# Attention stage of a decoder layer on 8 cores: the turned output of odd steps goes ahead of the scores, and two adaLN pieces change places

## The chip, the cores and the metric

The kernel runs on all 8 cores of one Trainium2 chip. No core talks to another: each takes one eighth of the tokens and reads all the weights. The time of a run is that of the slowest core, in microseconds (us). The engines are called PE (TensorE), VectorE (DVE in the rows), ScalarE (ACT), GpSimd (POOL, which here only issues weight loads) and SyncE (SP, which issues other transfers).

## What is computed

One layer of a decoder with adaLN conditioning, for a prompt of 8192 tokens and 128 sampled sequences of 8 tokens, model width 2048:

```python
mod = jnp.dot(jax.nn.silu(c), w_ada) + b_ada
sh1, sc1, g1, sh2, sc2, g2 = jnp.split(mod[:, None, :], 6, axis=-1)
u = layer_norm(x) * (1 + sc1) + sh1
proj = jnp.dot(u, w_in)
q, k, v, glu_a, glu_b, gate_a, gate_b = jnp.split(proj, SPLITS, axis=-1)
...
attn, k_state, v_state = attend(q, k, v, sinks)
glu = glu_a * jax.nn.sigmoid(glu_b)
conv = jax.nn.silu(layer_norm(causal_depthwise(conv_in, w_dw, b_dw), cn_gain, cn_bias))
merged = jax.nn.sigmoid(gate_a) * jnp.dot(attn, w_br_attn) + jax.nn.sigmoid(gate_b) * jnp.dot(conv, w_br_conv)
x = layer_norm(ALPHA * x + g1 * jnp.dot(merged, w_out), ln1_gain, ln1_bias)
u2 = layer_norm(x) * (1 + sc2) + sh2
h = jax.nn.silu(jnp.dot(u2, w_ffn_gate)) * jnp.dot(u2, w_ffn_up)
x = layer_norm(ALPHA * x + g2 * jnp.dot(h, w_ffn_down), ln2_gain, ln2_bias)
```

`attend` is attention with rotary embedding, a window of 128 positions, 16 query and 4 key heads of width 64, and a learned sink for each head in the softmax.

## The kernel before

A core holds 1024 prompt tokens (8 blocks of 128), a block in front of them for the window, and 16 sampled sequences (128 tokens). It is a hand-scheduled program: each engine has its own instruction stream, written out in the order in which it runs (`pe_program`, `act_program`, `dve_program`, `pool_program`, `sp_program`), and the streams meet at semaphores. Each engine counts what it has finished, and a wait names an event of another engine, as ("free", u): "the reader of unit u is done, its PSUM bank may be written". An engine that waits holds up all that stands behind in its stream.

The program normalizes x and turns it (to about 130 us), projects the gated linear units, v, k and the first fourth of q, with the convolution in between (to about 390 us), runs the attention stage (to about 621 us), then merge gates and branches, the output projection, and the feed-forward part until the end.

The change is in the attention stage. It has 36 steps (`ATT`, NU = 36): 32 for the prompt (four query groups i, eight blocks b each) and 4 for the sampled tokens. Two steps make a pair m, steps 2m and 2m+1. What a pair does:

- PE turns P (the exponentials) of the even step (`turn_p`, L795), makes masks and scores of the next pair (`scores`, L762, L764 and L771; for sampled tokens L776 to L785), turns P of the odd step, and then for each of the two steps: the first half of that step's projection (`fill`, L835), the turned output of the step before (`turn_o`, L822; L826 for sampled tokens), the second half, the product with the values (`values`, L806; L812 and L813), and then extra pieces (`extras`).
- VectorE takes the maxima of the next pair's scores in two halves (`biggest`, L1381 to L1385), and then for each step normalizes the values product into Ob (`norm`, L1410 to L1414), applies rope to the projected q (`rope_q`, L1396 to L1402) or does a pair of convolution normalizations (L1469 and L1470). Of sampled tokens it also copies the turned output (`turned_o`, L1426).
- ScalarE copies the turned P (`turned_p`, L1090), computes the next pair's exponentials in two halves (`exps`, L1078) and those of the sinks (L1083), copies the turned output of prompt steps into qT (`turned_o`, L1098), and, late in the stage, the merge gates (L1108).

PSUM has eight banks. Scores have banks 0 to 3, turned P bank 4, values product and turned output share bank 5, and projections, adaLN columns and gate rows take banks 6 and 7 in turn. So `values` of a step has to wait until the turned output of the step before has been copied out of bank 5, and a bank of 6 and 7 until its last reader is done.

What is projected, and where, is in a table (`pieces`): during steps 8i to 8i+5 the query group i+1 is projected, six pieces for three chunks of columns; from step 24 on two merge gates are. The scores of a new query group (pairs 3, 7 and 11, called block edges here) wait for rope of its last piece. The table also places eleven blocks of adaLN columns (`MIDDLE`, 32 small matmuls each, L626) and four gate rows (L637). An earlier adaLN block, `EARLY[("q", 0)]`, stands between the first projection of q and the stage. Weights come through a ring of four slots in the order of `ORDER`; POOL issues a load when the slot's last user on PE has finished.

Of the kernel before, what the change touches and what calls it, by code (L numbers as in the profile page):

```python
# [25 lines left out]
ALL = (0, 1, 2, 3, 4, 5, 6, 7)  # L26
ATT = [("p", b, i) for i in range(4) for b in range(8)] + [("s", n, 0) for n in range(4)]
NU = len(ATT)
# [30 lines left out]
def pieces():  # L59

    steps = [[] for n in range(NU + 2)]
    for i in range(3):
        for k in range(6):
            steps[8 * i + k].append(("proj", "q", i + 1, k // 2, k % 2))
        for k, n in enumerate((2, 6, 7)):
            steps[8 * i + n].append(MIDDLE[3 * i + k])
# [137 lines left out]
def emit(nc, at, bank, final):  # L204
# [51 lines left out]
    with ExitStack() as st:  # L256
# [323 lines left out]
        def pe_program(e):  # L580
            pe = Lane(e, pe_done, final)
# [140 lines left out]

            def early(*key):
                if key in EARLY:
                    ada_cols(*EARLY[key], ALL)

# [24 lines left out]
            release("q", 0)  # L751
            early("q", 0)

# [112 lines left out]

            scores(0)
            for m in range(NU // 2):
                turn_p(2 * m)
                if m + 1 < NU // 2:  # L870
                    if m + 1 < 16 and ATT[2 * m + 2][1] == 0:
                        pe.wait_ge(dve_done, ("rope", "q", ATT[2 * m + 2][2], 2))
                    if m + 1 == 16:
                        pe.wait_ge(mask_in, "all")
                        pe.wait_ge(cache_in, "all")
                        pe.wait_ge(dve_done, "qs")
                    scores(m + 1)
                turn_p(2 * m + 1)
                for n in (2 * m, 2 * m + 1):
                    fill(n, range(0, 8))  # L880
                    if n > 0:
                        pe.wait_ge(dve_done, ("free", ("O", n - 1)))
                        turn_o(n - 1)
# [119 lines left out]
        def act_program(e):  # L1003
# [108 lines left out]
            for m in range(NU // 2):  # L1112
                turned_p(2 * m)
                turned_p(2 * m + 1)
                if m + 1 < NU // 2:
                    exps(m + 1, 0)
                turned_o(2 * m - 1)
                if m + 1 < NU // 2:
                    exps(m + 1, 1)
# [87 lines left out]
        def dve_program(e):  # L1207
# [165 lines left out]
            convs("q", 2)  # L1373
            early("q", 0)

# [61 lines left out]
            biggest(0, 0)  # L1437
            biggest(0, 1)
            for n in range(NU):
                if n % 2 == 0 and n + 2 < NU:  # L1440
                    biggest(n // 2 + 1, 0)
                    biggest(n // 2 + 1, 1)
                if n > 0 and ATT[n - 1][0] == "s":
                    turned_o(n - 1)
# [326 lines left out]
```

## Time and profile before

| | us |
|---|---|
| runs of the kernel | 2190.02, 2184.68, 2189.99; median 2189.99 |
| the profiled execution, its own time | 2181.45 |
| span of its slowest core (core 0) | 2179.9 |
| spans of all cores | 2167.4 to 2179.9 |
| PE busy, of the span | 1961.5 (90%) |
| VectorE busy | 789.2 (36%) |
| ScalarE busy | 435.2 (20%) |

The span runs from the first to the last instruction of a core. PE is busy for 90% of it, and in the attention stage for less: 180.26 us of the 236.75 from 384.00 to 620.75. In the rows, a time in brackets is idle time of that engine just before the instruction, with what ended it. PE's instructions overlap their neighbours, so the distance from one start to the next is what an instruction costs, and its own length includes the run-out.

### The profile page before, as it was taken

The numbers are of one execution on the slowest core, as the hardware profiler recorded it, in microseconds if no ns is written. First come the engines' busy times: TensorE is split into PE (matmuls) and PEld (weight loads), VectorE is DVE, ScalarE is ACT, GpSimd is POOL, SyncE is SP. The second block draws the span as 40 slices with busy tenths as digits, with TensorE's granted clock in tenths as the row PEclk, the third lists the DMA queues.
The fourth block names the chain that finished last, engine by engine and source line by source line (L and its number), as shares of the span: only waits on it lengthen the run. The fifth ranks groups of instructions, "written<-read, shape, count | busy, mean of one in ns | idle before, by whom it ended". The sixth has DMA issues, their size and how long they took to land.

```text
span 2179.9 us, 33562 instructions; the slowest of 8 cores (2167.4 to 2179.9 us)
## 1 busy us (share of the span) xinstructions
PE 1961.5 (90%) x13924; PEld 1150.1 (53%) x13972; DVE 789.2 (36%) x1461; ACT 435.2 (20%) x789; POOL 91.0 (4%) x173
## 2 busy tenths in 40 slices
PE   1239899767889999999989999999999999999997
PEld 1225567445556666654446666545666644566543
DVE  2343455666632221237851111232111134211178
ACT  2311222454551111103660000000000000000012
POOL 1100000000000000000000000000000000000000
PEclk9989999998999999999999999999999999999999
DMA  9996566368464485585356897234394333533522
GB/s 194 218 186 106 113 129 122 68 108 133 77 125 99 78 146 99 87 153 193 136 116 117 161 193 171 46 70 85 71 152 82 66 63 54 103 70 72 97 98 116
DMA packets 50822, 249.24 MB, mean 114 GB/s; under 512 B 10120, under 2 KB 19848, under 8 KB 23056
## 3 DMA queue, kind: packets, MB, share of 16 engines
q0 software_dynamic: 28304, 171.97, 46.4%
q1 hardware_dynamic: 22368, 75.12, 11.0%
q8 instruction: 113, 1.85, 0.4%
q14 instruction: 37, 0.30, 0.1%
HBM read 393.51 MB, written 30.88 MB: 195 GB/s over the span
## 4 chain that ended last, share of the span: by engine, by line
PE 74%; DVE 10%; DMA 9%; issue 3%; ACT 3%; DVEq 0%; POOL 0%; SPq 0%; ACTq 0%; POOLq 0%
PE quad L616 58%; PE quad L703 6%; DMA ring<-wa 3%; PE quad L931 2%; PE quad L835 2%; DMA xs<-xin 2%; DVE tW L1499 1%; PE quad L715 1%; ACT P L1078 1%; PE quad L626 1%; DVE sx L1381 1%; DVE XR L1621 1%; DMA XP<-gluD 1%; ACT mergedT L1175 1%; DMA woR<-wo 1%
## 5 line engine op out<-in xcount | busy, mean ns | idle before, releaser
L616 PE MATMUL quad<-mergedT,ring 128*128 128x384 bf16 x4224 | 692.0, 327 | 7.0 <-ACT mergedT L1175 6.0
L616 PEld LDWEIGHTS quad<-mergedT,ring 128*128 128x128 bf16 x4224 | 413.3, 98 | 282.4 <-issue 11.9
L616 PE MATMUL quad<-ring,hT 128*128 128x512 bf16 x1128 | 247.4, 379 | 1.3
L616 PE MATMUL quad<-uT,ring 128*128 128x384 bf16 x1344 | 221.8, 327 | 0.0
L616 PEld LDWEIGHTS quad<-ring,hT 128*128 128x128 bf16 x1152 | 112.7, 98 | 135.7
L616 PEld LDWEIGHTS quad<-uT,ring 128*128 128x128 bf16 x1344 | 131.9, 98 | 87.9 <-issue 1.7
L626 PE MATMUL quad<-csT,ring 128*128 128x17 bf16 x1536 | 47.1, 173 | 116.2 <-ACT uT L1024 55.0
L703 PE MATMUL quad<-uT,ring 128*128 128x384 bf16 (+2 forms) x863 | 149.5, 332 | 0.1
L1578 DVE TENSOR_TENSOR hT<-quad,tA 128x384 bf16<-128x384 f32 x66 | 36.8, 557 | 306.3 <-PE quad L616 299.6
L1578 DVE TENSOR_TENSOR hT<-quad,tB 128x384 bf16<-128x384 f32 x66 | 36.8, 557 | 299.6 <-PE quad L616 299.6
L1200 ACT ACTIVATE tA<-quad 128x384 f32<-128x384 f32 x66 | 32.5, 492 | 557.6 <-PE quad L616 557.6
L703 PEld LDWEIGHTS quad<-uT,ring 128*128 128x128 bf16 x864 | 83.0, 98 | 58.2 <-issue 0.9
L626 PEld LDWEIGHTS quad<-csT,ring 128*128 128x128 bf16 x1536 | 44.8, 99 | 120.9 <-issue 118.7
L835 PE MATMUL quad<-uT,ring 128*128 128x384 bf16 x480 | 92.3, 341 | 5.2 <-DVE mod L1224 3.8
L433 POOL DMA_DIRECT2D ring<-w x75 | 39.8, 532 | 1311.8 <-PE quad L616 888.1
L1200 ACT ACTIVATE tB<-quad 128x384 f32<-128x384 f32 x66 | 32.5, 492 | 304.6 <-PE quad L616 304.6
L1134 ACT ACTIVATE sg<-quad 128x384 bf16<-128x384 f32 x84 | 40.5, 493 | 260.3 <-PE quad L616 260.3
L1603 DVE TENSOR_TENSOR tW<-quad,g2p 128x512 f32<-128x512 f32 x64 | 44.3, 692 | 132.0 <-PE quad L616 132.0
L931 PE MATMUL quad<-woR,mergedT 128*128 128x512 bf16 x351 | 79.5, 379 | 5.8 <-DVE tW L1548 2.1
L616 PE MATMUL quad<-convT,ring 128*128 128x384 bf16 x384 | 70.2, 326 | 0.0
L616 PE MATMUL quad<-qT,ring 128*128 128x384 bf16 x384 | 70.2, 326 | 0.0
L835 PEld LDWEIGHTS quad<-uT,ring 128*128 128x128 bf16 x480 | 45.7, 101 | 32.3 <-issue 10.3
(204 smaller groups left out, 1869.4 us busy)
## 6 DMA issues: line engine op xcount, KB each, us to landing
ring<-w POOLq DMA_DIRECT2D x75, 1024.0 KB, 11.1
ring<-wa POOLq DMA_DIRECT2D x48, 1024.0 KB, 17.8
ring<-wgt POOLq DMA_DIRECT2D x16, 1024.0 KB, 12.1
xs<-xin SPq DMA_DIRECT2D x10, 1024.0 KB, 14.3
XS<-xin SPq DMA_DIRECT2D x9, 1024.0 KB, 5.0
x1D<-XS SPq DMA_DIRECT2D x9, 1024.0 KB, 4.0
XR<-x1D SPq DMA_DIRECT2D x9, 1024.0 KB, 7.2
ring<-wbr POOLq DMA_DIRECT2D x8, 1024.0 KB, 10.7
```

The source lines that it names most:

```text
L433: ring_in[n % NRING].up(e.dma_start(out=ring[n % NRING][:], in_=src), n)
L616: ins = e.matmul(out, lhsT=lhsT, rhs=rhs, start=(i == 0), stop=(i == len(pairs) - 1))
L626: ins = e.matmul(p[:, jj * 32:jj * 32 + 17], lhsT=r[:, kc, jj * 128:(jj + 1) * 128], rhs=csT[:, kc, :], start=(kc == 0), stop=(kc == 15))
L703: ins = e.matmul(p[:, 0:hi - lo], lhsT=rv[:, kc, w * 128:(w + 1) * 128], rhs=uT[:, kc, lo:hi], start=(kc == 0), stop=(kc == 15))
L715: e.matmul(p[:, 0:256], lhsT=lhsT, rhs=XP[:, g, 160 + m:416 + m], start=(m == 0), stop=(m == 8), skip_group_check=True)
L835: ins = e.matmul(p[:, 0:384], lhsT=r[:, kc, w * 128:(w + 1) * 128], rhs=uT[:, kc, lo:hi], start=(kc == 0), stop=(kc == 15))
L931: ins = e.matmul(ps[b0 + n % 2], lhsT=mergedT[:, t, kc, :], rhs=r[:, (kc % 8) * 512:(kc % 8 + 1) * 512], start=(kc == 0), stop=(kc == 15))
L1078: act.go(e.activation(out=P[k][:, h, :], in_=ps[h][:, k * 256:k * 256 + 256], func=AF.Exp, bias=sx[:, k, 1, h:h + 1], scale=0.125), ("free ...
L1134: act.go(e.activation(out=sg[j % 3][:, w, c * 384:(c + 1) * 384], in_=p[:, 0:384], func=AF.Sigmoid), ("free", u))
L1200: act.go(e.activation(out=(tA if k % 2 == 0 else tB)[:], in_=p[:, 0:384], func=AF.Silu), ("free", u))
L1578: dve.go(e.tensor_tensor(out=hT[:, jj, c * 384:(c + 1) * 384], in0=p[:, 0:384], in1=(tA if k % 2 == 0 else tB)[:], op=ALU.mult), ("free", u))
L1603: dve.step(e.tensor_tensor(out=tW[:], in0=p[:], in1=(g2s if t == 8 else g2p)[:, cs], op=ALU.mult), ("free", u))
```

## The change

There are four edits:

1. In the table, the second of a query group's three adaLN blocks moves from step 8i+6 to step 8i+5, behind the last projection piece.
2. The adaLN block that stood in front of the stage is now issued behind the first scores, and takes a bank of 6 and 7 instead of the next of all eight. VectorE's addition for it goes behind the first two maxima.
3. On PE, the turned output of an odd step stands right behind the first transposes of P of the next pair, ahead of its masks and scores. That of an even step stays between the halves of the odd step's projection.
4. ScalarE's copy of the odd step's turned output goes ahead of the second copy of turned P and of all exponentials; VectorE's copies, for sampled tokens, ahead of the maxima.

```diff
--- before.py
+++ after.py
@@ -62,7 +62,7 @@
     for i in range(3):
         for k in range(6):
             steps[8 * i + k].append(("proj", "q", i + 1, k // 2, k % 2))
-        for k, n in enumerate((2, 6, 7)):
+        for k, n in enumerate((2, 5, 7)):
             steps[8 * i + n].append(MIDDLE[3 * i + k])
     for k in range(6):
         steps[24 + k].append(("proj", "gate", 0, k % 3, k // 3))
@@ -720,9 +720,9 @@
                 for g in CONV_AT.get(at, ()):
                     conv(g)
 
-            def early(*key):
+            def early(*key, among=ALL):
                 if key in EARLY:
-                    ada_cols(*EARLY[key], ALL)
+                    ada_cols(*EARLY[key], among)
 
             for kind, *a in glu_order():
                 if a[0] > 0:
@@ -749,7 +749,6 @@
                 proj("q", 0, CH, (0, 1), (c,))
                 convs("q", c)
             release("q", 0)
-            early("q", 0)
 
             def scores(m):
 
@@ -865,8 +864,12 @@
                             pe_done.up(e.matmul(p[:, 0:288], lhsT=onesq[:], rhs=src[:], start=True, stop=True), u)
 
             scores(0)
+            early("q", 0, among=(6, 7))
             for m in range(NU // 2):
                 turn_p(2 * m)
+                if m > 0:
+                    pe.wait_ge(dve_done, ("free", ("O", 2 * m - 1)))
+                    turn_o(2 * m - 1)
                 if m + 1 < NU // 2:
                     if m + 1 < 16 and ATT[2 * m + 2][1] == 0:
                         pe.wait_ge(dve_done, ("rope", "q", ATT[2 * m + 2][2], 2))
@@ -878,7 +881,7 @@
                 turn_p(2 * m + 1)
                 for n in (2 * m, 2 * m + 1):
                     fill(n, range(0, 8))
-                    if n > 0:
+                    if n % 2 == 1:
                         pe.wait_ge(dve_done, ("free", ("O", n - 1)))
                         turn_o(n - 1)
                     fill(n, range(8, 16))
@@ -1111,11 +1114,10 @@
             exps(0, 1)
             for m in range(NU // 2):
                 turned_p(2 * m)
+                turned_o(2 * m - 1)
                 turned_p(2 * m + 1)
                 if m + 1 < NU // 2:
                     exps(m + 1, 0)
-                turned_o(2 * m - 1)
-                if m + 1 < NU // 2:
                     exps(m + 1, 1)
                 gates(2 * m)
                 turned_o(2 * m)
@@ -1371,7 +1373,6 @@
                 if c > 0:
                     convs("q", c - 1)
             convs("q", 2)
-            early("q", 0)
 
             def biggest(m, half):
                 hs = slice(2 * half, 2 * half + 2)
@@ -1436,11 +1437,14 @@
 
             biggest(0, 0)
             biggest(0, 1)
+            early("q", 0)
             for n in range(NU):
+                if n > 0 and n % 2 == 0 and ATT[n - 1][0] == "s":
+                    turned_o(n - 1)
                 if n % 2 == 0 and n + 2 < NU:
                     biggest(n // 2 + 1, 0)
                     biggest(n // 2 + 1, 1)
-                if n > 0 and ATT[n - 1][0] == "s":
+                if n % 2 == 1 and ATT[n - 1][0] == "s":
                     turned_o(n - 1)
                 norm(n)
                 for kind, *a in PIECES[n]:
```

PE at pair 6, a pair without adaLN columns, which starts with the transposes of P_94. Before:

```order
L795 MATMUL quad<-identb,P_94 128x128 x8
L764 MATMUL quad<-mk,identb 128x512 x4
L771 MATMUL quad<-kT,qT 128x256 x16
L795 MATMUL quad<-identb,P_95 128x128 x8
L835 MATMUL quad<-uT,ring_165 128x384 x8
L822 MATMUL quad<-identb,Ob_99 128x128 x2
L835 MATMUL quad<-uT,ring_165 128x384 x8
L806 MATMUL quad<-vb,PT_96 128x65 x8
L835 MATMUL quad<-uT,ring_165 128x384 x8
```

The same place of the changed program:

```order
L794 MATMUL quad<-identb,P_94 128x128 x8
L821 MATMUL quad<-identb,Ob_99 128x128 x2
L763 MATMUL quad<-mk,identb 128x512 x4
L770 MATMUL quad<-kT,qT 128x256 x16
L794 MATMUL quad<-identb,P_95 128x128 x8
L834 MATMUL quad<-uT,ring_165 128x384 x16
L805 MATMUL quad<-vb,PT_96 128x65 x8
L834 MATMUL quad<-uT,ring_165 128x384 x8
```

The output of the odd step (Ob_99) moves from between the halves of the projection to behind the first transposes, and the sixteen matmuls of the projection now stand together.

PE at a block edge, from the last values of pair 6 to the last adaLN columns of pair 7. Before:

```order
L806 MATMUL quad<-vb,PT_97 128x65 x8
L795 MATMUL quad<-identb,P_94 128x128 x8
L762 MATMUL quad<-mk,identb 128x256 x8
L771 MATMUL quad<-kT,qT 128x256 x16
L795 MATMUL quad<-identb,P_95 128x128 x8
L822 MATMUL quad<-identb,Ob_99 128x128 x2
L806 MATMUL quad<-vb,PT_96 128x65 x8
L626 MATMUL quad<-csT,ring_163 128x17 x32
L822 MATMUL quad<-identb,Ob_98 128x128 x2
L806 MATMUL quad<-vb,PT_97 128x65 x8
L626 MATMUL quad<-csT,ring_164 128x17 x32
```

The same place of the changed program:

```order
L805 MATMUL quad<-vb,PT_97 128x65 x8
L626 MATMUL quad<-csT,ring_163 128x17 x32
L794 MATMUL quad<-identb,P_94 128x128 x8
L821 MATMUL quad<-identb,Ob_99 128x128 x2
L761 MATMUL quad<-mk,identb 128x256 x8
L770 MATMUL quad<-kT,qT 128x256 x16
L794 MATMUL quad<-identb,P_95 128x128 x8
L805 MATMUL quad<-vb,PT_96 128x65 x8
L821 MATMUL quad<-identb,Ob_98 128x128 x2
L805 MATMUL quad<-vb,PT_97 128x65 x8
L626 MATMUL quad<-csT,ring_164 128x17 x32
```

The adaLN columns on ring_163 move ahead of the transposes, and of the odd output (Ob_99) only the turning remains, ahead of the masks.

ScalarE in pair 2, from its first copy of turned P to the copy of the even output. Before:

```order
L1090 ACTIVATE PT_96<-quad 128x1024
L1090 ACTIVATE PT_97<-quad 128x1024
L1078 ACTIVATE P_94<-quad,sx 128x256 x2
L1078 ACTIVATE P_95<-quad,sx 128x256 x2
L1098 ACTIVATE qT<-quad 128x2x128
L1078 ACTIVATE P_94<-quad,sx 128x256 x2
L1078 ACTIVATE P_95<-quad,sx 128x256 x2
L1083 ACTIVATE se<-sx 128x8
L1098 ACTIVATE qT<-quad 128x2x128
```

The same place of the changed program:

```order
L1093 ACTIVATE PT_96<-quad 128x1024
L1101 ACTIVATE qT<-quad 128x2x128
L1093 ACTIVATE PT_97<-quad 128x1024
L1081 ACTIVATE P_94<-quad,sx 128x256 x2
L1081 ACTIVATE P_95<-quad,sx 128x256 x2
L1081 ACTIVATE P_94<-quad,sx 128x256 x2
L1081 ACTIVATE P_95<-quad,sx 128x256 x2
L1086 ACTIVATE se<-sx 128x8
L1101 ACTIVATE qT<-quad 128x2x128
```

The copy of the odd output into qT moves from between the halves of the exponentials to between the two copies of turned P.

## Rows read from the trace of the kernel before

**Rows 1.** Waits of PE, 388 to 625 us: total, times, longest.

```profile
PE quad L806 <- ACT qT L1098: 26.6, 18, 3.2
...
PE quad L795 <- ACT P L1078: 5.6, 1, 5.6
```

**Rows 2.** Busy time by engine in five pairs; then granted clock, DMA share, GB/s.

```profile
408.41:420.72 12.31, 9.44 (x126) 6.18 (x123) 7.71 (x19) 5.82 (x13) 0.00 (x0) 1.00 0.01 2
420.72:430.74 10.02, 8.48 (x94) 5.29 (x91) 7.61 (x18) 5.83 (x13) 0.00 (x0) 1.00 0.01 2
445.84:456.23 10.39, 8.49 (x89) 5.29 (x89) 5.57 (x12) 7.67 (x16) 0.22 (x1) 1.00 1.02 164
478.57:493.15 14.58, 7.86 (x138) 5.98 (x135) 9.49 (x22) 5.93 (x13) 3.18 (x6) 0.79 0.82 130
502.64:517.76 15.12, 12.33 (x127) 7.33 (x124) 7.71 (x19) 5.83 (x13) 0.00 (x0) 0.78 1.00 168
```

**Rows 3.** Timeline of PE, pair 2: start, length, engine, line, instruction, idle before.

```profile
420.48 0.41 PE L806 MATMUL quad<-vb,PT 128*128 128x65 bf16 x8
...
420.72 0.61 PE L795 MATMUL quad<-identb,P 128*128 128x128 bf16 x8
...
421.17 1.03 PE L764 MATMUL quad<-mk,identb 128*128 128x512 bf16 x4
...
423.14 1.46 PE L835 MATMUL quad<-uT,ring 128*128 128x384 bf16 x8
...
424.44 0.28 PE L822 MATMUL quad<-identb,Ob 128*128 128x128 bf16 x2
...
424.55 1.46 PE L835 MATMUL quad<-uT,ring 128*128 128x384 bf16 x8
...
427.55 0.40 PE L806 MATMUL quad<-vb,PT 128*128 128x65 bf16 x8 [1.54 <-ACT qT L1098]
```

**Rows 4.** Timeline of VectorE and ScalarE, pair 2.

```profile
421.00 0.16 DVE L1410 TENSOR_TENSOR sx<-quad,se 128x4 f32<-128x4 f32 x1 [3.27 <-PE quad L806]
...
421.40 0.42 DVE L1414 TENSOR_TENSOR Ob<-quad,sx 128x256 bf16<-128x256 f32 x1
...
423.27 0.55 DVE L1402 TENSOR_TENSOR qT<-rq,rq 128x384 bf16<-128x384 f32 x1
...
426.96 0.16 DVE L1385 TENSOR_TENSOR sx<-sx,sink 128x4 f32<-128x4 f32 x1
...
427.01 0.40 ACT L1098 ACTIVATE qT<-quad 128x256 bf16<-128x256 bf16 x1
...
428.69 0.27 ACT L1083 ACTIVATE se<-sx 128x8 f32<-128x8 f32 x1
```

**Rows 5.** Timeline of PE and VectorE at the edges, pairs 3 and 7.

```profile
433.98 1.03 PE L762 MATMUL quad<-mk,identb 128*128 128x256 bf16 x8 [2.63 <-DVE qT L1402]
...
438.86 0.17 DVE L1385 TENSOR_TENSOR sx<-sx,sink 128x4 f32<-128x4 f32 x1
...
443.69 0.40 PE L806 MATMUL quad<-vb,PT 128*128 128x65 bf16 x8 [0.62 <-ACT qT L1098]
...
489.95 0.60 PE L806 MATMUL quad<-vb,PT 128*128 128x65 bf16 x8 [0.62 <-ACT qT L1098]
```

**Rows 6.** Timeline of PE and VectorE, last pair.

```profile
607.90 0.76 DVE L1470 TENSOR_TENSOR Y<-Y,cr 128x576 f32<-128x576 f32 x1
...
609.75 0.41 PE L826 MATMUL quad<-identb,Ob 128*64 128x128 bf16 x8
...
610.27 2.49 DVE L1426 COPY qT<-quad 64x128 bf16<-64x128 bf16 x4 [1.62 <-PE quad L826]
...
612.91 0.23 PE L812 MATMUL quad<-vcb,PT 128*32 128x65 bf16 x4 [1.34 <-DVE qT L1426]
```

**Rows 7.** Timeline of POOL at the first block edge.

```profile
431.27 0.53 POOL L433 DMA_DIRECT2D ring<-w  x1 [39.01 <-PE quad L806]
```

**Rows 8.** DMA issues: times, size of each, median us to landing.

```profile
ring<-w POOLq DMA_DIRECT2D x75, 1024.0 KB, 11.1
```

## Prediction

> **What bounds the kernel now.** I read the profile in five steps. First the waits of PE alone, inside the attention stage of core 0, the slowest core (from about 391 to 621 us). Look at the longest line: the values product (L806) waits 18 times, 26.6 us in all, for ScalarE's copy of turned output into qT (L1098) [rows 1]. PE hardly waits after the stage, so what the stage loses the program loses. Second, a table of stretches, one for each pair of steps [rows 2]: a quiet pair (pair 2, from 420.72) takes 10.02 us with 8.48 of PE busy, the same pair with adaLN columns (pair 1) 12.31. Third, PE's instructions of the quiet pair [rows 3]. Fourth, VectorE's and ScalarE's in it, which say why PE waits [rows 4]. Fifth, the two places where pairs are longest, the block edges (pairs 3, 7, 11) [rows 5] and the last pair [rows 6].
>
> I count from T, the start of a pair's first transposes (420.72 in the quiet pair). PE's pieces, start to start [rows 3]: transposes of P 0.45, then masks, scores and second transposes 1.97, half a projection 1.30, a turned output 0.11, the values product 0.24 (420.48 to 420.72). A pair has one of each of the first two, four halves, two outputs and two values products: 0.45 + 1.97 + 5.20 + 0.22 + 0.48 = 8.32. It takes 10.02, so 1.70 is lost, at one spot, T+6.83, where the values wait for the copy: 1.54 shown as idle and 0.16 of a last matmul running out (1.46 for the eight, 1.30 to the next start). That copy (427.01) stands on ScalarE behind the first half of the next pair's exponentials, and these behind VectorE: its rope adds end at 423.82 (T+3.10), the two maxima follow until 427.12 (T+6.40), and behind the second exponentials the sink exponential ends at 428.96 (T+8.24) [rows 4].
>
> **The change part by part.**
>
> *The odd output turned early, quiet pairs (2, 6, 10).* It now needs VectorE's Ob of the step before, finished at 421.40 + 0.42 = 421.82, T+1.10 [rows 4]; a hop from VectorE to PE takes 0.15 (copies ending at 610.27 + 2.49 = 612.76, PE at 612.91 [rows 6]). So PE starts it at T+1.25, 0.80 after the transposes: a new wait, with masks and scores queued behind it. Scores and second transposes then end at 1.36 + 1.97 = T+3.33, the scores alone 0.46 earlier, T+2.87; with the hop from PE to VectorE (420.72 to 421.00, 0.28 [rows 3, 4]) the maxima can start at T+3.15. VectorE's rope adds keep it busy until T+3.10 anyway: the delay is covered, with nothing to spare. The copy on ScalarE moves ahead of the exponentials, so both halves of a projection run through and the values come at 3.33 + 2.60 = T+5.93, not T+6.83. PE reaches the second values product at 5.93 + 0.24 + 1.30 + 0.11 + 1.30 = T+8.88; its copy on ScalarE follows the sink exponential at T+8.24, takes 0.40 and a hop, T+8.79: no wait, by 0.09. End at T+9.12, a gain of 0.90 each, 2.7 for three. Bounds: 1.70 if the new wait vanished, 0.1 if its whole 0.80 went through to the exponentials.
>
> *Pairs with adaLN columns (1, 5, 9).* Their second projection waits for a bank which VectorE frees behind the normalization of the even step. That starts 0.52 behind the start of a values product (420.48 to 421.00), but not before the maxima end, T+6.40. Values at T+5.93 give T+6.45, against 6.83 + 0.52 = T+7.35 before, and all behind it keeps its distance: again 0.90 each, 2.7.
>
> *First pairs of a block (4, 8).* Here the previous Ob is long finished (adaLN and row products lie between), so there is no new wait. Pair 4 takes 10.39 [rows 2], 2.07 above its pieces; a table load on ScalarE stays and now holds up its second values, so I take back about half, 1.1. Pair 8 has the shorter wait only, 0.75. Together 1.85, bounds 0.8 and 3.4.
>
> *The adaLN columns moved from an edge's even step to the step before.* Nothing is added. They cost PE 0.96 (busy 9.44 against 8.48 [rows 2]) and used to stand behind the values of the edge; now they lie in front of its transposes, where PE waits for rope anyway: masks start at 433.98, T+3.24 (T = 430.74), as before [rows 5]. Behind the scores there is no projection and no copy left to wait for, so the even values run at T+5.2. Now VectorE sets the pace: maxima end at 439.03 (T+8.29), the normalization takes 0.82 (421.00 to 421.82), the even output is turned at T+9.26, and ScalarE's copy has to follow the sink exponential, 1.84 behind the maxima as in the quiet pair, T+10.13: with 0.40 and a hop the odd values start at T+10.68, against 443.69, T+12.95 [rows 5]. Gain 2.3 in pair 3. Pair 7 (T = 478.57), without the two statistics products, had them at 489.95, T+11.38: gain 0.7, and as much in pair 11. Sum 3.7.
>
> The moved columns release their ring slot earlier, which brings the load behind it forward: no loss. But the next block's query weights are issued by POOL at the edge (431.27 [rows 7]) and needed 2 us sooner, in some 15 us instead of 17; the typical load of that kind lands in 11.1 [rows 8]. Covered.
>
> *Early columns behind the first scores.* 0.96 us of PE goes from in front of a wait for rope into the 5.6 us wait for the first exponentials [rows 1]. The scores start when rope is done, so neither start moves: 0. Without that cover it would be 0.96.
>
> *Pairs with merge gates (12 to 16).* ScalarE also copies gates between sink exponential and turned output. By the same count pair 12 gains 0.4, pair 14 0.3, and pair 13 loses 0.25, since its bank is freed by that copy, which hangs on scores that now end later. Pair 15 loses 0.25 likewise, its sample scores being longer than VectorE's cover; pair 16 is even. Sum 0.2, bounds -1 and 2.
>
> *Last pair (17).* No scores follow. The odd output is turned near 607.2 instead of 609.75, and VectorE's four copies of it start when its conv pair ends, 607.90 + 0.76 = 608.66, instead of at 610.27 [rows 6]: values and all behind come 1.6 earlier.
>
> Sum: 2.7 + 2.7 + 1.85 + 3.7 + 0.2 + 1.6 = 12.75 us at an unchanged clock.
>
> **The clock.** PE ran partly at 1.2 instead of 2.4 GHz: pair 9 shows a granted clock of 0.78 and 15.12 us, pair 1, with the same instructions, 1.00 and 12.31 [rows 2]. A slow patch thus costs up to 2.8. It follows waits, though pair 2, with its 1.54, ran at 1.00. The stage sheds 12.75 us of PE's idle time, so I count half a patch less, 1.3, and in all 14.
> The Trainium skill ("TensorE: Matmul & The Clock Gate", section "HAM oscillation — how this bites in real kernels") says that idle gaps between bursts of matmuls drop the array to half clock, each time anew. That speaks against a change that adds a short wait to nine pairs; the quiet pair at 1.00 does not bear it out for a gap of this size.
>
> The profiled execution took 2181.45 (1.55 more than its span of 2179.9), 8.5 below the median of the three runs, 2189.99. Less 14 these are 2167.5 and **2176**; I forecast the median's counterpart.
>
> **The rivals.**
> 1. *More slow patches (slower).* Each of nine pairs with the new wait in front of the scores (1, 2, 5, 6, 9, 10, 13, 14, 15) gets a patch like pair 9's: 25 - 13 = 12 us lost, 2202. For: patches stand in the stage now. Against: less idle time overall. It ends slower by over 0.3% (6.6 us) from seven patches more. Chance 0.04.
> 2. *The delay of the scores goes through.* VectorE's maxima start late, and ScalarE's copy for the even step becomes the wait, as the covers above are 0.0 and 0.09. At worst the six pairs of the first two parts gain 0.1 each, 4.8 less, and with the small terms 7 us are left: 2183. For: the thin margins. Against: a copy of 0.40 is gone from between the exponentials. Chance 0.16.
> 3. *The clock recovers.* Patches like that of pair 9 go at two or three places: 7 more, gain 20, 2170. Chance 0.2.
> 4. *It does nothing more later on*, because something there doesn't move. PE's few waits behind the stage hang on work that starts from its end; only weights landing 3 us late at the three edges would take back 9, 2185. Chance 0.04.
> The forecast, 2172 to 2180, has 0.56.
>
> **How the numbers follow.** A measurement here tells 0.3%, 6.6 us, from no change. Faster: 0.56 + 0.2 + half of rival 2, 0.84. Same: the other half and rival 4, 0.12. Slower 0.04. The range runs from 2165, rival 3 with the 5 us by which the runs differ, to 2185, beyond rival 2.
>
> **What would show it.** In the trace after: the wait of L806 for qT gone from plain pairs, in its place some 0.8 for Ob at each odd output; quiet pairs at 9.1, those with columns at 11.4; pair 3 at 12.8; the last pair 1.6 shorter; masks at an edge still waiting for rope; the stage 14 shorter and the rest as before. Wrong, if the maxima of quiet pairs start over 0.2 later than T+3.1, if the second values wait, or if the granted clock of the pairs falls.

## The result, and the profile of the kernel after

The changed kernel takes 2173.02 us (median of five runs) against 2188.36 for five runs of the kernel before beside them. One of the five took 2347.86, with four cores at a granted clock of 0.88 to 0.90 against 0.98 on the others, and the ratio leaves it out. The ratio is 0.993, with an interval of 0.9916 to 0.9945: faster by 0.7%. The forecast was 2176, in a range of 2165 to 2185. The profiled execution has a span of 2169.6 us on its slowest core, which is core 0 again, against 2179.9; the eight cores span 2158.4 to 2169.6.

On core 0 the attention stage, counted from the first transposes of P to the first gate matmul behind the last pair, went from 221.95 us (398.80 to 620.75) to 210.24 (402.10 to 612.34): 11.71 less. Behind it the rest takes 1557.26 instead of 1559.15. In front of it the stage began 3.3 us later; that is spread between executions and not the change, since over the profiled executions shown here the first transposes start anywhere from 397.99 to 404.37. So the two profiled executions differ by 10.3 us, less than the medians. Counted the same way, the stage of the other seven cores lost 8.4 to 16.3 us, 13.2 in the mean of all eight.

First the waits of PE in the stage (388 to 625 us; total, times, longest), which answer to [rows 1]:

```profile
PE quad L821 <- DVE Ob L1415: 16.5, 13, 4.3
...
PE quad L805 <- ACT qT L1101: 3.2, 4, 1.0
...
PE quad L805 <- issue: 1.9, 1, 1.9
```

The line that led the list, the values product waiting for ScalarE's copy, has shrunk from 26.6 us in 18 waits to 3.2 in 4. In its place stands the wait for Ob at the turned output. Of its 16.5 us, 6.1 are the new wait of the forecast, in ten pieces of 0.16 to 0.83; the other 10.3 are the even outputs of the three edges (2.24, 3.75 and 4.35). The total is not what it costs: that has to be read pair by pair.

Second the same table of stretches as in [rows 2] (length; busy time of PE, weight loads, VectorE, ScalarE, POOL; granted clock; DMA share; GB/s). In order: pairs 1, 3, 4, 6, 8, 9 and 16, each from the start of its first transposes, pair 3 from the end of the last values product, as its moved columns now stand in front of the transposes.

```profile
411.80:423.22 11.42, 9.44 (x126) 6.26 (x123) 7.71 (x19) 5.94 (x13) 0.00 (x0) 1.00 0.01 2
...
432.66:447.50 14.84, 10.09 (x143) 7.12 (x139) 9.02 (x24) 7.54 (x15) 3.17 (x6) 0.73 0.82 119
447.50:457.65 10.15, 9.53 (x90) 5.93 (x90) 5.57 (x12) 7.01 (x14) 0.00 (x0) 0.89 1.01 154
...
469.07:478.19 9.12, 8.48 (x94) 5.37 (x91) 7.61 (x18) 5.83 (x13) 0.00 (x0) 1.00 0.01 2
...
492.13:501.37 9.24, 9.24 (x89) 5.95 (x89) 7.08 (x14) 5.83 (x13) 0.00 (x0) 0.90 1.03 162
501.37:512.79 11.42, 9.44 (x126) 6.26 (x123) 7.71 (x19) 5.94 (x13) 0.00 (x0) 1.00 1.02 163
...
582.16:599.12 16.96, 13.39 (x299) 8.97 (x299) 10.27 (x20) 6.43 (x14) 0.00 (x0) 0.90 0.08 18
```

Pair 1 went from 12.31 to 11.42 and a quiet pair from 10.02 to 9.12, with the same busy time: 0.89 and 0.90 of idle time gone. Pair 9 went from 15.12 to 11.42, because its clock came back from 0.78 to 1.00 as well. But pair 4, at 1.00 before, is now at 0.89 and won only 0.24, and pair 8, whose 9.24 us are busy throughout, won 0.25.

Third PE in a quiet pair (start, length, engine, line, instruction, idle before). Before, this was [rows 3]; here it is pair 6, T = 469.07.

```profile
469.07 0.61 PE L794 MATMUL quad<-identb,P 128*128 128x128 bf16 x8
470.32 0.27 PE L821 MATMUL quad<-identb,Ob 128*128 128x128 bf16 x2 [0.64 <-DVE Ob L1415]
...
472.39 2.76 PE L834 MATMUL quad<-uT,ring 128*128 128x384 bf16 x16
474.99 0.41 PE L805 MATMUL quad<-vb,PT 128*128 128x65 bf16 x8
...
477.94 0.41 PE L805 MATMUL quad<-vb,PT 128*128 128x65 bf16 x8
```

The turned output starts at T+1.25, the projection runs through in one piece, the values come at T+5.92 and T+8.87, and the pair ends at T+9.12. The forecast had T+1.25, T+5.93, T+8.88 and T+9.12.

Fourth VectorE and ScalarE, as in [rows 4]: one row of pair 2 (T = 423.22), then pair 6.

```profile
426.72 1.23 DVE L1382 TENSOR_REDUCE sx<-quad 128x4 f32<-128x1024 f32 x1 [0.41 <-PE quad L794]
...
469.75 0.42 DVE L1415 TENSOR_TENSOR Ob<-quad,sx 128x256 bf16<-128x256 f32 x1
...
470.70 0.38 ACT L1101 ACTIVATE qT<-quad 128x256 bf16<-128x256 bf16 x1
...
472.20 1.22 DVE L1382 TENSOR_REDUCE sx<-quad 128x4 f32<-128x1024 f32 x1
...
473.91 3.22 ACT L1081 ACTIVATE P<-quad,sx 128x256 bf16<-128x256 f32 x8 [0.23 <-DVE sx L1386]
```

Ob is finished at 469.75 + 0.42 = 470.17, 0.15 ahead of PE's start: the hop was right. The copy (470.70) stands in front of the exponentials (473.91), where ScalarE has nothing else to do. In pair 6 the maxima start at T+3.13 without a wait. In pair 2 they wait 0.41 and start at T+3.50.

Fifth the edges, pairs 3 and 7, as in [rows 5]. T is counted as in the forecast, from the end of the last values product, 432.66 and 478.19, since the moved columns stand between it and the transposes:

```profile
435.90 1.78 PE L761 MATMUL quad<-mk,identb 128*128 128x256 bf16 x8 [1.71 <-DVE mod L1226]
...
444.30 0.60 PE L805 MATMUL quad<-vb,PT 128*128 128x65 bf16 x8 [0.80 <-ACT qT L1101]
...
447.50 1.03 PE L794 MATMUL quad<-identb,P 128*128 128x128 bf16 x8
...
487.56 0.37 PE L821 MATMUL quad<-identb,Ob 128*128 128x128 bf16 x2 [3.75 <-DVE Ob L1415]
488.93 0.60 PE L805 MATMUL quad<-vb,PT 128*128 128x65 bf16 x8 [1.00 <-ACT qT L1101]
```

The masks of pair 3 start at T+3.24, as forecast. They wait 1.71 instead of 2.63, as the columns now fill 0.9 of that wait, but take 1.78 instead of 1.03: PE is at its lower level, 1.2 GHz (the granted clock of these 1.78 us is 0.53). The odd values come at T+11.64 in pair 3 and T+10.74 in pair 7, and the first transposes of pair 4 (447.50) take 1.03 instead of the 0.61 of a pair at full clock.

Sixth the last pair, T = 599.12, as in [rows 6]:

```profile
600.31 0.41 PE L825 MATMUL quad<-identb,Ob 128*64 128x128 bf16 x8 [0.57 <-DVE Ob L1415]
601.67 2.51 DVE L1427 COPY qT<-quad 64x128 bf16<-64x128 bf16 x4
...
604.32 0.23 PE L811 MATMUL quad<-vcb,PT 128*32 128x65 bf16 x4
```

The copies start at T+2.55 instead of T+4.24, the values at T+5.20 instead of T+6.88.

### The profile page after: what moved, and what is told of

Its sections match the earlier page's. It is cut to its first block, busy times and chain, and to the rows that moved or that the text cites. A ratio compares the mean times of both kernels' runs of the same rounds, so it can differ in the third digit from the quotient of the medians.

```text
span 2169.6 us, 33563 instructions; the slowest of 8 cores (2158.4 to 2169.6 us)
## 1 busy us (share of the span) xinstructions
PE 1958.3 (90%) x13924; PEld 1150.0 (53%) x13972; DVE 789.4 (36%) x1461; ACT 436.1 (20%) x789; POOL 91.0 (4%) x173
## 3 DMA queue, kind: packets, MB, share of 16 engines
q8 instruction: 113, 1.85, 0.4%
## 4 chain that ended last, share of the span: by engine, by line
PE 77%; DMA 8%; DVE 8%; issue 3%; ACT 3%; DVEq 0%; POOL 0%; SPq 0%; ACTq 0%; POOLq 0%
PE quad L616 59%; PE quad L703 6%; DMA ring<-wa 5%; PE quad L934 4%; PE quad L834 3%; DMA xs<-xin 2%; PE quad L715 1%; DVE tW L1503 1%; PE quad L626 1%; DVE sx L1382 1%; DVE XR L1625 1%; ACT mergedT L1177 1%; DVE tmp L1616 1%; DMA XP<-gluD 1%; DMA dwR<-w 1%
```

## The experiments

Ratios are to runs of the kernel before on the same chip, with their 95% intervals. Pair lengths are those of the slowest core of each kernel, from one pair's first transposes to the next. In the kernels that have edit 1, this counts 0.81 of moved columns to pairs 2, 6 and 10 instead of 3, 7 and 11.

**The changed kernel once more (r0_after).** No edit.

> The changed kernel once more, beside the three that take it apart. Expected 0.993 of the time before (0.992 to 0.995); quiet pairs 9.1 us, pairs with adaLN columns 11.4.

Measured: 0.9936 (0.9919 to 0.9952). Quiet pairs 6 and 10 take 9.12 and pairs with columns 11.42 again. The stage is 209.55 long.

**The turn alone (e1_turn_only).** Edits 1 and 2 are undone, 3 and 4 kept:

```diff
-        for k, n in enumerate((2, 5, 7)):
+        for k, n in enumerate((2, 6, 7)):
...
+            early("q", 0)
...
             scores(0)
-            early("q", 0, among=(6, 7))
```

> Only the odd output turned early and its copy moved; both adaLN blocks stand where they stood before the change. Theory A (the turn earns the gain, the table merely moves columns from one wait into another): at edges 7 and 11 the columns behind the even values lie in the wait for VectorE's normalization, so odd values still start some 10.7 to 11.1 us behind the last values of the pair before; at edge 3 the second statistics product waits for the bank of the columns, about 1 us lost. In all 0.5 to 1.5 us slower than the changed kernel, ratio 0.993 to 0.995 of before. Rival B (the table carries the edges): the 3.7 us of the edges are lost, edge pairs back at 15.1, 14.6 and 15.3, ratio about 0.995 to 0.996.

Measured: 0.9937 (0.9917 to 0.9957), the whole gain. Its pair 1 by the table of stretches, columns as above:

```profile
408.64:420.06 11.42, 9.44 (x126) 6.26 (x123) 7.71 (x19) 5.93 (x13) 0.00 (x0) 1.00 0.01 2
```

The stage is 210.36 long against 210.24 in the changed kernel (209.3 against 208.8 in the mean of the cores). Edges 7 and 11 take 13.95 and 14.30 here, as in the changed kernel (13.94 and 14.32): rival B fell, as the moved columns are not what shortens these two. They do shorten edge 3 (pairs 2 and 3 together 24.28 us against 25.41 here), but at pairs 4 and 8 the changed kernel gives back 0.6 and 0.4 (10.15 against 9.53, 9.24 against 8.85).

**The adaLN blocks alone (e2_ada_only).** Edits 1 and 2 in the kernel before, without 3 and 4:

```diff
-        for k, n in enumerate((2, 6, 7)):
+        for k, n in enumerate((2, 5, 7)):
...
-            early("q", 0)
...
             scores(0)
+            early("q", 0, among=(6, 7))
```

> Only the two adaLN blocks moved, the outputs turned as before the change. Theory A: plain pairs stay at 10.0 and 12.3, the even values of an edge still wait for ScalarE's copy until T+8.7, and the columns that are gone behind them give about 0.4 each at edges 7 and 11 and 1 to 1.7 at edge 3: 1.5 to 2.5 us in all, ratio 0.999, not to be told from before. Rival B: the edges gain 3.7 us or more here, ratio 0.998 or less, with edge 3 at 13 us.

Measured: 1.0 (0.9989 to 1.0011). PE's wait for the copy is as long as in [rows 1]:

```profile
PE quad L805 <- ACT qT L1098: 26.3, 18, 3.2
```

So the gain is the turn's. By themselves the two places of the adaLN blocks are worth nothing that these runs can tell from zero (the interval ends at 0.1%).

**PE's turn without ScalarE's (e3_copy_late).** The changed kernel with the copy put back between the two halves of the exponentials:

```diff
                 turned_p(2 * m)
-                turned_o(2 * m - 1)
                 turned_p(2 * m + 1)
                 if m + 1 < NU // 2:
                     exps(m + 1, 0)
+                turned_o(2 * m - 1)
+                if m + 1 < NU // 2:
                     exps(m + 1, 1)
```

> The changed kernel with ScalarE's copy of the odd output back between the halves of the exponentials; PE's and VectorE's order as changed. Theory A (the wait is for the copy's place on ScalarE, not for PE's turn): the values product again waits until T+6.8, quiet pairs at 10.0, pairs with columns at 12.3, edges' even values at T+8.7; what stays is the last pair (1.6) and the moved columns (about 2), ratio 0.998 to 0.999. Rival C (PE's order alone frees it): quiet pairs at 9.1 to 9.4 and a ratio of 0.993 to 0.995.

Measured: 0.9997 (0.9987 to 1.0008): nearly nothing is left (in the traces, 2.1 us of the stage in the mean of the cores, with the last pair at 12.8). The waits of PE, then pair 9 in the table of stretches:

```profile
PE quad L805 <- ACT qT L1101: 22.1, 18, 3.3
PE quad L821 <- DVE Ob L1416: 8.2, 11, 1.3
```

```profile
505.66:520.78 15.12, 12.49 (x127) 7.35 (x124) 7.71 (x19) 5.83 (x13) 0.00 (x0) 0.78 1.00 168
```

PE now pays the new wait and the old one. An earlier place on PE is worth something only if the copy that PE waits for moves as well. On this core, the slowest, pair 9 is back at 15.12 and 0.78, what it was in [rows 2]. With the same three waits (0.64, 0.74 and 1.24 to 1.34) it took 13.60 to 13.62 on three other cores of this execution and 12.32 or 12.33 on four. Core 0:

```profile
502.39:514.72 12.33, 9.60 (x126) 6.20 (x123) 7.71 (x19) 5.84 (x13) 0.00 (x0) 1.00 1.03 169
```

**Is the new wait paid? (e4_behind_scores).** The odd output turned behind the next scores:

```diff
                 turn_p(2 * m)
-                if m > 0:
-                    pe.wait_ge(dve_done, ("free", ("O", 2 * m - 1)))
-                    turn_o(2 * m - 1)
                 if m + 1 < NU // 2:
...
                     scores(m + 1)
+                if m > 0:
+                    pe.wait_ge(dve_done, ("free", ("O", 2 * m - 1)))
+                    turn_o(2 * m - 1)
                 turn_p(2 * m + 1)
```

> The changed kernel with one block moved: the odd step's output is turned behind the scores of the next pair instead of ahead of them, so that the 0.64 to 0.80 us in which TensorE now waits there for Ob have the scores in front of them. Theory A (a quiet pair of 9.12 us is now bound by the chain from VectorE's maxima to ScalarE's exponentials and back to the first transposes, and the new wait lies beside it): quiet pairs end at 9.0 to 9.1, pairs with columns stay at 11.4; only the pairs with gate columns, where TensorE itself is late, gain, 0.3 to 0.9 each, about 2 us in all and a ratio to the kernel before of 0.992 to 0.993. Theory D (the new wait is paid in full in every pair): quiet pairs 8.3, pairs with columns 10.6, about 7 us below the changed kernel, 0.990.

Measured: 0.9928 (0.9872 to 0.9984), too wide to tell it from the changed kernel, as the runs of that call scatter. The trace decides between the theories. Pairs 1, 2 and 5 by the table of stretches:

```profile
411.46:422.88 11.42, 9.28 (x127) 6.25 (x124) 7.70 (x19) 6.04 (x13) 0.00 (x0) 1.00 0.01 2
422.88:431.95 9.07, 8.48 (x95) 5.30 (x92) 7.61 (x18) 5.93 (x13) 0.00 (x0) 1.00 0.00 1
456.81:469.90 13.09, 10.94 (x126) 6.94 (x123) 7.71 (x19) 6.04 (x13) 0.00 (x0) 0.87 0.58 110
```

Pair 1 stays at 11.42 and the quiet pair ends at 9.07, so theory D (8.3 and 10.6) fell: in plain pairs the 0.64 us of the new wait lie beside the chain over VectorE and ScalarE and cost next to nothing. But the time that it no longer takes turns up at the next wait, for a bank: 2.15 us in one piece instead of 0.64 and 1.35. In pairs 5 and 9 half clock follows (13.09 and 13.10 instead of 11.42), on all eight cores; in pair 1 it does so on one core only. Pair 5:

```profile
465.28 1.66 PE L834 MATMUL quad<-uT,ring 128*128 128x384 bf16 x8 [2.15 <-DVE mod L1226]
```

Pairs 8, 12, 13 and 14 won 0.5, 0.9, 0.4 and 0.4. The stage, 210.58, is as long as before the edit; the 2 us that theory A expected are there, and pairs 5 and 9 give 3.3 back to the clock.

**PE kept busy at the edges (e5_busy, e5_again).** Matmuls with a product that nobody reads, behind the even values of the edges, where PE waits for Ob:

```diff
+BUSY = {6: (12, (4,)), 14: (20, (6, 7)), 22: (24, (6, 7))}
...
+            def keep_busy(n):
+                count, among = BUSY.get(n, (0, ()))
+                if count:
+                    p = ps[take(("busy", n), among)]
+                    for k in range(count):
+                        e.matmul(p[:, 0:384], lhsT=identb[:], rhs=uT[:, 0, 128:512], start=True, stop=True)
...
                     extras(n)
+                    keep_busy(n)
```

> The changed kernel with added matmuls whose product nobody reads (384 columns each, 12, 20 and 24 of them) in TensorE's waits behind the even steps' values at the three edges between groups (steps 6, 14 and 22). Nothing of the computation is left out. Theory E (the low clock at the edges, 0.73 to 0.84 of full in pairs 3, 7 and 11, and the late start of pairs 4, 8 and 12, follow TensorE's idle time just before): the granted clock stays up, pair 7 goes from 13.94 to 12.1 to 12.4 us and pair 8 from 9.24 to 8.4 to 8.9, the other two edges likewise, about 2 us for each edge with the pair behind it, 6 us in all and a ratio to the kernel before of about 0.991. Theory F (the clock falls in any case, or the added matmuls stand in the way of the transposes): no change against the changed kernel, 0.9936, or slower.

Measured: 0.9945 (0.9895 to 0.9994), again too wide. In its trace one wait grew, of the kind that the profile puts down to "issue", where PE waited for nothing that it shows:

```profile
572.82 0.28 PE L785 MATMUL quad<-kT,qs 32*32 32x128 bf16 x1 [5.35 <-issue]
```

> The kernel with added matmuls at the three edges once more, on another chip, since the interval of the first run was wide. In its trace theory E held at the edges (pair 3 1.5 us shorter than in the changed kernel, pair 11 0.9, pair 13 1.7), but one wait of TensorE in pair 15 that hangs on nothing the profile shows grew from 1.90 to 5.35 us. Theory E: 0.991 to 0.992; theory F: 0.9936 or more. If that wait depends on where the program's instructions lie, it is over 4 us again, in the middle of the scores of the sample.

Measured: 0.9914 (0.9897 to 0.9931). That is below the 0.9936 of the changed kernel, but the intervals overlap. Edges 3 and 11 of this second run, counted from the end of the last values as above:

```profile
435.13:448.45 13.32, 10.72 (x154) 7.87 (x151) 9.00 (x24) 7.54 (x15) 2.94 (x6) 0.87 0.92 140
...
521.46:534.70 13.24, 10.19 (x162) 7.31 (x159) 11.48 (x25) 5.83 (x13) 1.89 (x4) 1.00 0.89 145
```

They were 14.84 at 0.73 and 14.32 at 0.84. Pairs 4 and 12 behind them went from 10.15 to 9.11 and from 9.44 to 8.55, pair 13 from 13.51 to 11.84. Edge 7 won only 0.37 (13.57) and pair 8 nothing (9.22). Of the 6 us expected, 1.5 + 1.0 + 0.4 + 1.1 + 0.9 = 4.9 show at the edges and the pairs behind them, and 1.7 at pair 13. So theory E held at two edges of three on this core. At edge 7 it holds on other cores: on five of the sixteen that the two runs have, pair 7 runs at 1.00 and takes 12.04 to 12.06, and pair 8 takes 8.41 or 8.42, as theory E expected. Core 0 of the second run, edge 7 and pair 8:

```profile
476.64:489.49 12.85, 9.54 (x158) 6.91 (x154) 9.48 (x22) 5.83 (x13) 2.41 (x5) 1.00 0.90 153
489.49:497.91 8.42, 8.42 (x89) 5.31 (x89) 7.09 (x14) 5.83 (x13) 0.76 (x2) 1.00 1.03 161
```

The low clock of the edges follows PE's idle time and is not fixed to the place; that the same matmuls do not keep it up on every core stays open. The wait on "issue" stood at the same instruction again, 3.69 us long on this core instead of over 4, and 5.35 on core 1.

**A trial for a faster kernel (e6_all, e6_again).** e4 and e5 together, the last adaLN block of groups 2 and 3 one step earlier, and added matmuls in the other long waits of the stage:

```diff
-        for k, n in enumerate((2, 5, 7)):
+        for k, n in enumerate((2, 5, 6 if i > 0 else 7)):
...
+BUSY = {-1: (24, (4,)), 5: (8, (0,)), 13: (8, (0,)), 21: (8, (0,)), 6: (12, (4,)), 14: (16, (4,)), 22: (19, (4,)), 26: (7, (4,)), 32: (6, (4,))}
```

> A trial for a faster kernel: the changed kernel with the odd output turned behind the next scores, the last block of the modulation of groups 2 and 3 one step earlier, and added matmuls that nobody reads in all long waits of TensorE in the attention stage (24 ahead of the first transposes, 8 ahead of the masks at each edge, 12, 16 and 19 behind the even values at the edges, 7 and 6 behind steps 26 and 32). Nothing of the computation is left out. If theory A and theory E both hold, their gains add up, with the first pairs and the masks at full clock besides: 10 to 14 us below the changed kernel, ratio 0.987 to 0.990 to the kernel before. The rival (the added matmuls delay what the waits were for, and what is won at one edge is lost at the next wait): no better than 0.992.

Measured: 0.9897 (0.9831 to 0.9963).

> The trial for a faster kernel once more, on another chip, since the interval of the first run was wide. Theories A and E together: 0.988 to 0.990; the rival: no better than 0.992.

Measured: 0.9888 (0.9872 to 0.9904), clear of the changed kernel. The stage is 199.16 us. One of its pairs with columns, pair 1:

```profile
411.36:424.11 12.75, 10.59 (x127) 6.74 (x124) 7.72 (x19) 6.05 (x13) 0.00 (x0) 0.87 0.01 3
```

It has e4's one long wait (2.16 us), and here half clock comes with it in pair 1 as well; pair 9, with the same wait, took 11.43. Which part of this trial gave how much was not taken apart.

**Pair 9 of the kernel before (e7_before_pair9).** Nine matmuls that nobody reads, in the wait of 1.54 us ahead of the values of step 18:

```diff
                     fill(n, range(8, 16))
+                    if n == 18:
+                        p = ps[take(("busy", n), (4,))]
+                        for k in range(9):
+                            e.matmul(p[:, 0:384], lhsT=identb[:], rhs=uT[:, 0, 128:512], start=True, stop=True)
                     values(n)
```

> The kernel before with nine added matmuls that nobody reads (384 columns each, 0.16 us each by the pieces of a projection) in TensorE's wait of 1.54 us ahead of the values of step 18, in pair 9 alone, which takes 15.12 us at a granted clock of 0.78 in the kernel before and 11.42 at 1.00 in the changed one. Theory G (the slow clock of pair 9 follows the waits of 1.54 and 1.25 us that stand close together there): with the first filled the clock stays up and the pair takes 12.3, 2.8 us less, ratio about 0.9987. Rival H (the slow clock comes from elsewhere, the pair's place in the program): 15.1 again, 1.0.

Measured: 0.999 (0.9978 to 1.0002). PE's added matmuls, then the pair by the table of stretches:

```profile
513.67 1.63 PE L888 MATMUL quad<-uT,identb 128*128 128x384 bf16 x9
```

```profile
508.55:520.92 12.37, 11.10 (x135) 7.12 (x132) 7.71 (x19) 5.82 (x13) 0.00 (x0) 1.00 1.00 157
```

The pair takes 12.37 at a clock of 1.00 where it took 15.12 at 0.78: theory G. The other cores agree: pair 9 took 12.33 to 12.38 on all eight here, against 15.11 or 15.12 on seven of the kernel before and 13.66 on the eighth. The 2.75 us are seen in the trace; the ratio, 0.1% with an interval that touches 1, agrees and proves nothing alone.

**The mixed order (e8_mixed).** e6 with the odd output ahead of the scores in plain pairs and at edges, behind them only where PE itself is late:

```diff
+BEHIND_SCORES = (4, 8, 12, 13, 14, 15, 16, 17)
...
                 turn_p(2 * m)
+                if m > 0 and m not in BEHIND_SCORES:
+                    pe.wait_ge(dve_done, ("free", ("O", 2 * m - 1)))
+                    turn_o(2 * m - 1)
...
-                if m > 0:
+                if m in BEHIND_SCORES:
```

> The trial for a faster kernel, with the odd output turned behind the scores only in pairs 4, 8 and 12 to 17 (where TensorE is late itself) and ahead of them, as in the changed kernel, in the plain pairs 1, 2, 5, 6, 9 and 10 and at the edges. In the trial before this one the plain pairs with columns 1 and 5 took 12.76 and 12.79 us, with a wait of 2.15 us in one piece and half clock behind it, against 11.42 in the changed kernel. If that follows from the one long wait, both pairs come back to 11.42, 2 to 3 us less in all, ratio 0.987 to 0.989; the rival: no gain against the trial before.

Measured: 0.987 (0.9851 to 0.9889), the fastest of all. Pairs 1 and 5:

```profile
411.32:422.75 11.43, 9.44 (x127) 6.27 (x123) 7.71 (x19) 5.95 (x13) 0.00 (x0) 1.00 0.01 2
...
455.38:466.80 11.42, 9.60 (x126) 6.34 (x123) 7.78 (x19) 5.95 (x13) 0.00 (x0) 1.00 0.81 149
```

Both are back at 11.42 and full clock, as expected, and the stage is 197.08 us, 13.2 below the changed kernel. Against e6 the intervals overlap. In the trace pairs 1 and 5 win 3.0 us against e6_again, and pairs 3 and 4 lose 1.6 on this core (12.40 and 9.97 against 11.78 and 9.00), where the clock falls; pairs 16 and 17 scatter.

## Why the prediction came out right, and which steps missed

The total was right: 14 us forecast, 15.3 measured between the medians, 11.7 in the stage of core 0 and 13.2 in the mean of the cores. The turn and its copy did what the forecast said of them, but for part of pair 2. That the sum came so near is in part luck: on core 0 first pairs and edges fell 3.2 short, and pair 9's clock, which had no term of its own, gave 2.8 where 1.3 was hedged.

| term | forecast | core 0 | mean of the cores |
|---|---|---|---|
| quiet pairs 2, 6, 10 | 2.7 | 2.4 | 2.4 |
| pairs with columns 1, 5, 9 | 2.7 | 2.7, and 2.8 of clock in pair 9 | 5.5, clock included |
| first pairs of a block 4, 8 | 1.85 | 0.5 | 0.3 |
| edges 3, 7, 11 | 3.7 | 1.9 | 2.3 |
| early columns (pair 0) | 0 | -0.1 | -0.2 |
| pairs 12 to 16 | 0.2 | 0.1 | 0.8 |
| last pair | 1.6 | 1.5 | 2.2 |
| half a slow patch | 1.3 | in pair 9, above | above |
| sum | 14 | 11.7 | 13.2 |

**Quiet pairs.** Right in 6 and 10 to 0.01 us, with every start on the way. Pair 2 ends at T+9.44: the maxima start 0.37 later than in pair 6, and the odd step's values 0.33 later: rival 2 in small, once in three. Scores (T+2.32) and the last rope add (T+2.54) start there as in pair 6, so what holds the maxima stays open. It recurs: pair 2 takes 9.44 or 9.45 on all eight cores of the changed kernel and 9.42 in e1. By the forecast's own sign (maxima over 0.2 late) this pair was wrong.

**Pairs with columns.** Right: 11.42 in all three. e3 shows that the step named for it is the cause: with the copy late, pair 1 takes 12.32 again on all eight cores, and pairs 5 and 9 take 12.32 where their clock stays up.

**The new wait.** Right in place and size (0.64 shown as idle), and covered as forecast: e4 takes it away and plain pairs keep their length.

**First pairs of a block.** The step that failed is the clock that I took over. I charged their pieces at the clock of before (1.00 in pair 4 [rows 2]). Now both begin at half clock (0.57 over the first 2.5 us of pair 4). Where they are spared that, in e5_again, pair 4 takes 9.11, against 9.29 by the forecast, and pair 8 on core 0 takes 8.42, against 8.74. So the idle time went as forecast, and the clock took most of it back; a falling clock was among the signs of being wrong.

**Edges.** Pairs 7 and 11 won 0.6 and 1.0 against 0.7 each. Pair 3 won 0.3 instead of 2.3: its odd values came at T+11.64 instead of T+10.68 (T+12.95 before), and what follows them took 3.2 us instead of 2.15 (443.69 to 445.84), the gate row 1.89 instead of 1.05. The step that failed is the same, the sum "at an unchanged clock": the stretch went from 0.89 to 0.73. e5_again gives back 1.5 of the missing 2.0 by keeping PE busy, and core 7 of the changed kernel, at 0.93, took 13.41 without that. A second step failed behind the numbers: the whole 3.7 was booked under the moved columns. e1, which leaves them where they were, wins the same 0.6 and 1.0 at edges 7 and 11, so there the gain is the turn's; only edge 3 needs the move (15.99 in e1).

**The clock.** Half a patch was a hedge, and too small for pair 9. It takes 15.1 on seven cores of eight in the kernel before and on five in e2, and 11.42 or 11.43 on every core of the changed kernel, r0_after, e1, both runs of e5 and e8; and e7 turns it on all eight by filling one wait. Rival 3, the clock that recovers, was right at this place (2.8 us), and its opposite was right at pairs 4 and 8. I gave the place no row of its own, though [rows 2] had it at 0.78 beside a twin at 1.00.
The Trainium skill ("TensorE: Matmul & The Clock Gate", section "HAM oscillation — how this bites in real kernels") says that idle gaps between bursts drop the array to half clock. The trace agrees in pair 9, 0.78 with both waits and 1.00 with one filled, and in pair 5 of e4; the waits of 0.64 and 1.34 us that the change leaves in pairs with columns did not do it in pairs 1, 5 and 9, and those of e3 did it on some cores and not on others.

**Rivals 1 and 4.** Of the nine pairs that rival 1 names only pair 13 has a clock below 1.00 on core 0, and its 0.87 is that of before; pair 15 went from 0.89 to 1.00 there, and is at 0.89 and 0.90 on two other cores. Weights were not late: no wait for them stands among PE's in the stage.

**Pairs 12 to 16.** The sum of 0.1 hides 2.1 won in pair 15 and 2.8 lost in pair 16. The change has no part in either that these runs show. Both pairs have waits on "issue" (below), and they vary from core to core of one execution: pair 15 took 11.97 to 16.16 before and 12.41 to 16.55 after, and the two pairs together 29.1 in the mean of the cores, before as after. My count by copies and banks, 0.2, could not see that.

## What to carry to other kernels

When a wait between two engines is to go, move the work on both of them: in plain pairs PE's turned output alone was worth nothing, with the copy it waits for moved too it was worth 0.9 us in a pair. Then ask where the idle time goes that is left: two waits of 0.64 and 1.34 us ran at full clock, one of 2.15 us in their place cost 1.7 us in two pairs of three, and the mixed order with matmuls that nobody reads in the long waits took as much again off the stage as the change did (13.2 us). Work out a pair at both levels of the clock, and look for a twin of it in the trace that runs at the other: the same pair on another core is one.

## What the runs showed of the hardware

**Half clock is only partly repeatable.** In the changed order the pairs with columns never fell to it: pairs 1, 5 and 9 took 11.42 or 11.43 on all eight cores in six runs (the changed kernel, r0_after, e1, both of e5, e8). In the order of before, pair 9 took 15.11 or 15.12 on seven cores and 13.66 on one, and its twin, pair 1, 12.32 or 12.33 on all eight; in e3 pair 9 went from 12.32 to 15.11 with the same waits. The transfers beside a pair (DMA share 1.00 in pair 9, 0.01 in pair 1) are not enough to bring it about: beside the same share pair 9 runs at 1.00 in the changed kernel and in e7. Whether what PE did before decides it was not tried.

**PE's instruction stream can be late.** The waits on "issue" mostly sit near the matmuls for the sampled tokens, which are many and short (four in a row of 0.23 us). In the changed kernel:

```profile
577.94 0.36 PE L805 MATMUL quad<-vb,PT 128*128 128x65 bf16 x6 [1.90 <-issue]
...
585.94 0.24 PE L783 MATMUL quad<-kcT,qs 32*32 32x128 bf16 x4 [1.15 <-issue]
```

Both stand in the middle of a group of equal matmuls. Counted over all that the profile records on PE's queue (matmuls, weight loads and control instructions), the first is number 9148 and the second 9403. In the thirteen profiles, with eight cores each, the stage has 162 waits on "issue" of over 0.3 us, and every one stands 187 to 189 behind a multiple of 256 in this count, whatever instruction is there: the values product here, scores of the sampled tokens in e5, a projection in e7. Each ends 1.19 to 1.60 us after a transfer of 16 KB has landed on the core's queue q8, of the kind "instruction"; for the first wait above the profile has its start between 575.5 and 575.8:

```profile
q8 instruction: 1, 0.02, 20.3%
```

In the whole execution core 0 has 113 such transfers and 28924 records on PE's queue, one transfer for each 256. So what PE waits for is its next instructions. Added matmuls move what stands at the spot. The length is not set by that alone: at one spot it went from 0.37 to 2.97 us over the cores of the kernel before, and from 0.74 to 5.35 in e5_busy.
The Trainium skill ("Runtime: NRT & Kernel Launch", section "Instruction fetch mechanics") says that an engine's instructions are fetched in blocks of 256 while it works on, and that the cost of crossing to the next is mostly hidden. The steps of 256 agree with the block; that the cost is hidden the trace does not bear out at these places. Why some of these transfers come late stays open.
